# A transformer trunk on eight cores: the first two weight units in contiguous pieces, with the work behind them reordered

### Which function is being tuned?

```python
hn = rms_norm(h, norm_mix_pre[layer])          # h = x, layer 0
z = jax.nn.gelu(hn @ w_in + b_in)              # w_in: 1024 x 4096
u, v = jnp.split(z, 2, axis=-1)
v = layer_norm(v, ln_g, ln_b)
...                                            # gating, w_out, SwiGLU, attention, SwiGLU
```

### What was edited?

- Units 0 and 1 are laid out in memory piece by piece: quarters of unit 0 (256 KB) and halves of unit 1 (512 KB), each contiguous; each is loaded by its own DMA with its own semaphore, and its rounding waits for that piece alone.
- TensorE's 20 transposes behind those of x become 6, with 4 more behind the first piece's two products. The low product of piece 0 (and 2) comes behind the high products of piece 1 (and 3).
- ScalarE: the own rows' second square moves from ahead of piece 0 to behind unit 1; the bias rounding moves from ahead of unit 2 to behind it.
- VectorE: the low part of x's second half moves behind the last two pieces of unit 0; the bias split moves behind unit 2.

```diff
--- before.py
+++ after.py
@@ -117,7 +117,8 @@
 
 
 WARM_START = 26
-WARM_ROWS = 20
+WARM_ROWS = 6
+WARM_PIECE = 4
 BUSY_NORM = 11
 BUSY_SOFTMAX = 5
 
@@ -310,7 +311,7 @@
     loaded = [sem(f"loaded{r}") for r in range(NR + NR_MORE + NR_FIRST)]
     w_hi, w_lo, unit_done = sem("w_hi"), sem("w_lo"), sem("unit_done")
 
-    first_loaded = sem("first_loaded")
+    first_loaded = [sem(f"first_loaded{e}") for e in range(len(EARLY))]
     piece_hi, piece_lo = sem("piece_hi"), sem("piece_lo")
     x_loaded = {t: sem(f"x_loaded_{t}") for t in tiles}
     b_loaded, b_rounded, b_split, b_zeroed, bias_first = [
@@ -441,10 +442,11 @@
                     sp.wait_ge(w_lo, split(before) + 1)
                 sp.dma_start(raw[r][:, :], weights[i]).then_inc(loaded[r], 16)
 
-            def load_first():
-                for e, landed in enumerate((first_loaded, loaded[0])):
-                    c = slice(e * UNIT // 2, (e + 1) * UNIT // 2)
-                    sp.dma_start(raw[0][:, c], weights[0, :, c]).then_inc(landed, 16)
+            def load_piece(u, p):
+                n = PIECES[u]
+                landed = loaded[u] if p == n - 1 else first_loaded[EARLY.index((u, p))]
+                rows_of = weights[u, p * P // n:(p + 1) * P // n, :].rearrange("r (a c) -> (r a) c", a=n)
+                sp.dma_start(raw[u][:, piece(u, p)], rows_of).then_inc(landed, 16)
 
             def load_spatial():
 
@@ -462,8 +464,10 @@
 
             sp.dma_start(h_own[:, :], x_own).then_inc(x_loaded["o"], 16)
             sp.dma_start(h_halo[:, :], x_halo).then_inc(x_loaded["h"], 16)
-            load_first()
-            for i in range(1, UNITS):
+            for u, n in PIECES.items():
+                for p in range(n):
+                    load_piece(u, p)
+            for i in range(len(PIECES), UNITS):
                 if i == NR + NR_FIRST:
                     load_spatial()
                 if i == NR + 4:
@@ -683,9 +687,10 @@
                         own_pass(XS, 0, WH, 0, [own[p]], BANK, first=0)
                         pe.wait_ge(x_lo, x_before(0, "o", 0) + p + 1)
                         own_pass(XS, 1, WH, 0, [own[p]], BANK)
-                        if p % 2 == 0:
-                            pe.wait_ge(*piece_of(0, p, w_lo, piece_lo))
-                            own_pass(XS, 0, WL, 0, [own[p]], BANK)
+                        if p == 0:
+                            keep_warm(S_BANK, WARM_PIECE)
+                    pe.wait_ge(*piece_of(0, 2 * h, w_lo, piece_lo))
+                    own_pass(XS, 0, WL, 0, [own[2 * h]], BANK)
                     x_there(0, "h")
                     halo_pass(WH, 0, halo[2 * h:2 * h + 2], BANK, first=0)
                     pe.wait_ge(*piece_of(0, 2 * h + 1, w_lo, piece_lo))
@@ -1116,7 +1121,7 @@
                 nc.scalar.activation(halo, halo, ACT.Gelu_apprx_tanh, scale=h_rstd["h"][:, 0:1]).then_inc(act_halo, 1)
 
             def hi_piece(u, p):
-                act.wait_ge(first_loaded if (u, p) in ((0, 0), (0, 1)) else loaded[u], 16)
+                act.wait_ge(loaded[u] if p == PIECES[u] - 1 else first_loaded[EARLY.index((u, p))], 16)
                 c = piece(u, p)
                 nc.scalar.activation(WH[u][:, c], raw[u][:, c], ACT.Copy).then_inc(piece_of(u, p, w_hi, piece_hi)[0], 1)
 
@@ -1150,7 +1155,6 @@
                 act.dma_start(b_raw[32 * q:32 * q + B_SLABS, :], b_slabs).then_inc(b_loaded, 16)
             square_h(0, "o", [0])
             xt_hi(0, "o", 0)
-            square_h(0, "o", [1])
             hi_piece(0, 0)
             hi_piece(0, 1)
             xt_hi(0, "h", 0)
@@ -1159,9 +1163,10 @@
             xt_hi(0, "o", 1)
             hi_piece(1, 0)
             hi_piece(1, 1)
+            square_h(0, "o", [1])
             square_h(0, "h")
+            hi(2)
             round_bias()
-            hi(2)
             round_factors()
             slab_factors(0)
             slab_factors(1)
@@ -1473,13 +1478,13 @@
             lo_piece(0, 0)
             xt_lo(0, "h", 0)
             lo_piece(0, 1)
-            xt_lo(0, "o", 1)
             lo_piece(0, 2)
             lo_piece(0, 3)
+            xt_lo(0, "o", 1)
             lo_piece(1, 0)
             lo_piece(1, 1)
+            lo(2)
             split_bias()
-            lo(2)
             split_factors()
             for i in range(len(PIECES) + 1, NW):
                 lo(i)
@@ -1750,6 +1755,8 @@
         gate_up_units(gate_up[0]), ffn_down_units(down[0]), kv, in_units(w_q), down_units(w_o),
         gate_up_units(gate_up[1]), ffn_down_units(down[1])])
     assert weights.shape == (UNITS, P, UNIT)
+    for u, n in PIECES.items():
+        weights[u] = weights[u].reshape(P, n, UNIT // n).transpose(1, 0, 2).reshape(P, UNIT)
     mix_pre, mix_post = np.asarray(norm_mix_pre), np.asarray(norm_mix_post)
     ffn_pre, ffn_post = np.asarray(norm_ffn_pre), np.asarray(norm_ffn_post)
     gains = np.stack([mix_pre[0], ffn_pre[0], np.asarray(kv_norm), mix_pre[1], ffn_pre[1],
```

### What did one profiled run look like?

How to read it: one execution, slowest core, us unless ns; L and a number is a source line. 1 busy time by engine, 2 the same in 40 slices (tenths; PEclk the granted TensorE clock), 3 DMA queues, 4 the chain that set the end, 5 groups by cost and what they waited for, 6 DMA issues and landing times.

```text
span 454.0 us, 5351 instructions; the slowest of 8 cores (449.2 to 454.0 us)
## 1 busy us (share of the span) xinstructions
PE 437.0 (96%) x2041; PEld 349.5 (77%) x2041; DVE 339.6 (75%) x368; ACT 281.1 (62%) x339; POOL 33.9 (7%) x53
## 2 busy tenths in 40 slices
PE   7899999999999999999999999999798999999994
PEld 7588887776887787888888888867566788888883
DVE  2759689999446969667666664479838999999882
ACT  3888655552536786565655635486556997777751
POOL 3302020000010600000000000130000100000000
PEclk9999999999999999999999999999969999999999
DMA  8999969856442499866567665520997799999931
GB/s 194 345 341 336 328 238 279 289 220 224 160 174 92 175 284 292 311 215 248 191 195 253 211 245 213 182 94 28 292 339 262 255 314 329 352 341 341 349 134 46
DMA packets 16957, 110.19 MB, mean 243 GB/s; under 512 B 2506, under 2 KB 2506, under 8 KB 4388
## 3 DMA queue, kind: packets, MB, share of 16 engines
q1 hardware_dynamic: 16740, 109.78, 71.4%
q10 hardware_dynamic: 192, 0.07, 0.1%
HBM read 109.32 MB, written 0.52 MB: 242 GB/s over the span
## 4 chain that ended last, share of the span: by engine, by line
PE 73%; DVE 16%; ACT 3%; issue 3%; DMA 2%; POOL 1%; SPq 0%; DVEq 0%; POOLq 0%; ACTq 0%
PE ps L584 48%; PE ps L591 18%; DVE WL L1324 6%; DMA raw<-weights 2%; PE ps L738 1%; DVE u_own L1463 1%; DVE XS L1341 1%; PE ps L716 1%; PE ps L884 1%; ACT WH L1028 1%; PE ps L740 1%; DVE v_next L1448 1%; DVE v_own L1453 1%; PE ps L952 1%; PE ps L935 1%
## 5 line engine op out<-in xcount | busy, mean ns | idle before, releaser
L1324 DVE TENSOR_TENSOR WL<-raw,WH 128x2048 fp32r<-128x2048 f32 x94 | 214.0, 2287 | 52.4 <-ACT WH L1028 51.6
L1028 ACT ACTIVATE WH<-raw 128x2048 fp32r<-128x2048 f32 x96 | 183.5, 1916 | 61.3 <-PE ps L584 59.2
L584 PE MATMUL ps<-WH,XS 128*128 128x512 f32 x480 | 121.1, 393 | 1.1 <-ACT WH L1121 1.0
L584 PEld LDWEIGHTS ps<-WH,XS 128*128 128x128 f32 x480 | 89.1, 188 | 20.4 <-ACT WH L1121 1.2
L584 PE MATMUL ps<-WL,XS 128*128 128x512 f32 x240 | 65.3, 391 | 1.1 <-DVE WL L1405 1.1
L584 PE MATMUL ps<-WH,HS 128*128 128x512 f32 x240 | 59.6, 390 | 0.0
L584 PEld LDWEIGHTS ps<-WL,XS 128*128 128x128 f32 x240 | 45.0, 188 | 11.5 <-DVE WL L1405 2.2
L584 PEld LDWEIGHTS ps<-WH,HS 128*128 128x128 f32 x240 | 44.9, 188 | 9.3
L591 PE MATMUL ps<-WH,XS 128*128 128x512 f32 x152 | 42.7, 400 | 0.1
L591 PE MATMUL ps<-WL,XS 128*128 128x512 f32 x152 | 41.4, 392 | 0.2
L591 PEld LDWEIGHTS ps<-WL,XS 128*128 128x128 f32 x152 | 28.3, 188 | 7.2 <-DVE WL L1324 1.5
(11 more groups left out here) (173 smaller groups left out, 422.8 us busy)
## 6 DMA issues: line engine op xcount, KB each, us to landing
raw<-weights SPq DMA_DIRECT2D x98, 1024.0 KB, 9.7
ln<-ln_gb SPq DMA_DIRECT2D x4, 512.0 KB, 16.2
g_post<-gains SPq DMA_DIRECT2D x4, 512.0 KB, 8.1
raw<-weights SPq DMA_DIRECT2D x2, 512.0 KB, 10.2
h_own<-x_own SPq DMA_DIRECT2D x1, 512.0 KB, 5.9
y<-xn_own SPq DMA_DIRECT2D x2, 256.0 KB, 2.1
h_halo<-x_halo SPq DMA_DIRECT2D x1, 256.0 KB, 7.1
ws<-ws_first SPq DMA_DIRECT2D x1, 256.0 KB, 21.2
```

The costliest lines, as they stand in the source:

```text
L584: mm = nc.tensor.matmul(dst, own_part(x, k, part), w[split(u) % NW][:, slot * width:(slot + 1) * width], start=k == first, stop=k == last)
L1028: nc.scalar.activation(WH[split(i) % NW][:, :], raw[r][:, :], ACT.Copy).then_inc(w_hi, 1)
L1324: nc.vector.tensor_tensor(WL[split(i) % NW][:, :], raw[RAW[i][0]][:, :], f(WH[split(i) % NW][:, :]), ALU.subtract).then_inc(w_lo, 1)
```

### How fast was the old version?

| | before |
|---|---|
| time, median of 3 | 455.56 us (455.51 to 468.27) |
| time of the profiled execution | 455.8 us |
| its span, slowest core (core 3) | 454.0 us (all cores: 449.2 to 454.0) |
| granted TensorE clock, core 3 | 0.991 |
| TensorE busy | 437.0 us, 96% of the span |
| VectorE, ScalarE, GpSimd busy | 339.6, 281.1, 33.9 us |
| DMA | 110.19 MB, mean 243 GB/s |

### What did the forecast say?

The prediction took TensorE's waits in the opening for weights to land and be split as the bound; gains of about 1.5 us or 0 to 0.3 us, by GpSimd's spread, were weighed to 0.8 us: 454.8 us, range 453.3 to 456.8.

### Did it help?

New time over old: 1.0364, so slower.

| | before | changed |
|---|---|---|
| time, median of 5 | 457.8 us (455.51 to 468.27) | 472.36 us (468.95 to 473.51) |
| ratio | | 1.0364, interval 1.0288 to 1.044: slower |
| time of the profiled execution | 455.8 us | 472.36 us |
| its span, slowest core | 454.0 us | 470.6 us (all cores: 466.2 to 470.6) |
| granted TensorE clock by core | 0.991 to 0.999 | 0.921 to 0.935 |

In all five executions of the changed kernel at least two cores had a mean clock under 0.94, and the slowest core took 467.1 us or more. The ratio compares executions in which the two dies agree; for the changed kernel these are the two in which all eight cores ran at the lower clock.

A forecast was written before the change was run, and what follows sets the result against it.

The forecast's parts named there:

- The first piece lands 1 to 1.5 us sooner: Opening, unit 0: quarters instead of halves land the first piece an estimated 1 to 1.5 us sooner, with TensorE free.
- The low pieces come sooner, slab 0 alone could end 2 us earlier: Unit 0: moved square and low x piece advance low pieces about 2 us more; slab 0 could end before 23.67 us.
- GpSimd's chain of both statistics may come behind the low split of unit 2: End of slab 0: if GpSimd's last spread misses slipping ahead, TensorE passes near 23.4 to 24 us, gain 0 to 0.3.
- If TensorE passes near 21.5 us, it waits about 1 us for unit 3: After slab 0, spread ahead of the split: unit 3's rounding stands behind the factors; gain about 1.5 us.
- Sum: 0.8 us gained: Whole opening: both cases of GpSimd's last spread, gain about 1.5 us or 0 to 0.3 us, weighed to 0.8 us.
- From 24 to 40 us it is busy without a gap: TensorE after the opening: no gaps from 24 to 40 us, so whatever it gains before should be carried on.
- The strongest way to the other side: GpSimd's doubled chain ends only near 25.5 us, TensorE starts unit 2 1.8 us later than before: 457.3 us.

### Why was the prediction wrong?

The prediction was 454.8 us, between 453.3 and 456.8; measured were 472.36 us against 457.8, ratio 1.0364 (1.0288 to 1.044).

**The main cause** is TensorE's clock. With the new order TensorE works without a gap from about 12 us up to the fall, where each core of the kernel before stands idle for 1.0 to 1.5 us between 12 and 18 us, and at 17.8 to 19.5 us the granted clock fell from 1.00 to 0.81 on all eight cores and came back near 180 us. A product of 512 columns then takes 0.2625 instead of 0.227 us. From 24 to 178 us core 7 did 608 products and transposes (292 and 316), where core 3 of the kernel before did 689 (339 and 350): 81 at 0.227 us are 18 us, which is the lengthening of the span, 454.0 to 470.6, and what the opening gained. That much the traces show. That the missing pause is what makes the fall frequent rests on one added wait: with the 20 warming transposes back in the changed kernel, 15 of 24 pairs of neighbouring cores fell, in 6 of 6 executions (a pair counts as fallen when its mean clock is under 0.95; an execution has four); with TensorE also held back for 1 to 2 us before unit 1, none of 40 did in ten executions, and that kernel took 454.86 us. These two ran on different chips. On one and the same chip the wait alone, added to the changed kernel, took the executions with a fallen pair from 7 of 12 to 3 of 10, which points the same way and is too few to settle it.

The fall is a matter of odds. On the first chip of the later runs 5 of 12 executions of the changed kernel had none and a median of 454.09 us, inside the predicted range; in the result all five had one. By medians of all executions it was 469.07 against 455.77 us on that first chip, so the change loses there too.

**The steps of the prediction, one by one.**

- *The first piece lands 1 to 1.5 us sooner as it has half the bytes.* About right. In the mean over eight cores it is rounded at 8.6 us (8.9 in a second trace of the changed kernel) instead of 10.7. With only the loads of before put back it was 9.9 us, so some 1.0 to 1.3 us belong to the quarters; the rest is no larger than what traces with the same loads differ by (9.9 to 10.7 us).
- *The low pieces come sooner, slab 0 alone could end 2 us earlier.* Right, and a little more: the transposes behind slab 0 start at 20.3 instead of 22.9 us in the mean.
- *GpSimd's chain of both statistics may come behind the low split of unit 2.* Both cases came, core by core. On seven of the eight cores the last spread began ahead of that split and took 0.34 us (on the slowest core 0.06 us ahead), where on the slowest core before it took 2.37 us beside it; on one core it began 0.20 us behind the split and took 2.29 us, and the transposes started at 21.40 us, about 1.1 us behind the mean. In a second execution, in which one pair had fallen, it was six and two.
- *If TensorE passes near 21.5 us, it waits about 1 us for unit 3: gain about 1.5 us.* From 23.67 to 21.5, less 1, is 1.2 and not 1.5. The wait did not come: the slowest core had no gap from 12 to 100 us, and on the six cores of that second execution that kept the clock the only wait between 24 and 100 us was one of 0.3 or 0.4 us, on two of them, for a VectorE result of another kind and not for unit 3.
- *Sum: 0.8 us gained.* Of the right size: the five executions of the changed kernel without a fall had a median of 454.09 us, ratio 0.9971 (0.9952 to 0.999), which is 1.3 us, within 0.5 to 2.2. Of the 2.3 us by which the transposes behind slab 0 came sooner in the profiled execution of that run, 1 us did not reach the slowest core; where it went was not followed.
- *"From 24 to 40 us it is busy without a gap, so what TensorE gains before that should be carried on".* This is the step that failed. It takes for granted that a busy TensorE does the same work in each microsecond whatever went before. In 24 to 40 us it was busy for all 16 us again and did 63 instead of 71 products. The clock had no term in the sum, and none in the range.
- *The strongest way to the other side was a late GpSimd chain, 457.3 us.* It came on one core of eight only, far from 25.5 us (with the loads of before put back on all eight, where TensorE waited up to about 2 us for it); and the true one was not named, though there was a trace of it: of the three times of before, 455.56, 468.27 and 455.51, the one in the middle is as long as a kernel with a fallen pair (467.6 to 468.7 us in four of the six such executions of the kernel before). The stakes were to be read there: a change in the opening could make the rare case the common one.

The Trainium skill, in "TensorE: Matmul & The Clock Gate", part 1 (the section "Seeing it yourself"), tells of a peak-current limiter that takes the clock of a die to 13/16, 1.95 GHz, when three or more of its cores run dense matmuls. The value agrees: 0.81 was granted. By that page an all-core kernel of this kind should run at 0.81 as a rule; in the profiled execution of the kernel before all eight cores kept 1.00 up to 300 us, so the measurement decides, and the question for such a kernel is what sets the fall off.

**What else was ruled out.** The missing warming transposes: with the 20 put back the fall came in 6 of 6 executions, and the kernel before with 6 instead of 20 took 455.96 us, ratio 1.0011 (0.9987 to 1.0036). The quarter loads and the contiguous layout, as what the fall needs: with the loads of before in the changed kernel, 5 of 6 executions had fallen pairs, at a median of 474.68 us. Pure chance: the changed kernel had fallen pairs in 12 of 17 executions in all, the kernel before in 8 of 38 of the two chips of the experiments, and by its times in 2 of 5 beside the result.

**What stays open.** Why a pause of 1 to 2 us at 15 to 17 us should protect the long stretch of unbroken work behind it, and how late the pause has to come. The kernel before is without a gap from 18 to 100 us as well, and in most executions the clock does not fall; and in the kernel before with fewer transposes one core had no gap from about 11 us on and kept 1.00 from 16 us on (it was at 0.50 for some 3 us before that). Which part of the new order matters, on TensorE, ScalarE or VectorE, was not taken apart. Whether the size of the step, the cores doing it at one time, or the work of the other engines sets it off was not tried. Nor was the place of the fall traced in the few executions of the kernel before that had one; in four of six the fallen cores had a mean clock of 0.943, which two pairs of the changed kernel had too, where its others had 0.92 to 0.936; so it seems to last less long there.

### What carries over to other kernels?

A kernel with all cores of the chip on dense matmuls can lose more by how it enters its sustained stretch than it can gain in its opening: here 1.3 us of gain against some 17 us of lower clock. Look at the granted clock of each core and at the outliers among the times before a change to the opening is trusted, and judge such a change by how many executions keep the clock, not by the best one. If taking the last waits out of an opening brings a lower clock, one short wait put back just ahead of the sustained work is worth a trial: here it cost 0.8 us in the executions without a fall (454.9 against 454.1 us on the same chip), and it kept the clock in seven of ten executions, and with the 20 transposes, on another chip, in ten of ten.

### What did the runs show of the hardware?

- The granted clock of 0.81 is neither of TensorE's two levels, 1.2 and 2.4 GHz. It came on pairs of neighbouring cores, in any number from one pair to four, and not on whole dies: the page of the Trainium skill named above has the limiter act on a die as a whole, and eight cores with one pair fallen (cores 4 and 5 at 0.932, the others at 0.985 to 0.999) show otherwise.
- In all 18 fallen cores of the four traces with a fall it lasted 159 to 162 us (worked out from the clock in windows of 1 us): it began at 17.8 to 20.2 us and was given back at 177.5 to 180.6 us, and the two cores of a pair agree to 0.1 us. TensorE went on working: in the changed kernel core 7 was busy for all of 100 to 182 us and for 117.4 of the 118 us behind, at 1.00. So in these traces it was not held as long as the load lasted. It is not always so: in three executions without a trace, one each of the kernel before (510.81 us), the changed kernel with the pause (509.39) and the one with the loads of before (513.9), one or two pairs had a mean clock of 0.807 to 0.819 over the whole span.
- At 0.81 of the clock a product of 512 columns took 0.2625 us, which is 512 columns at 13/16 of 2.4 GHz; at full clock it took 0.227, more than 512 / 2.4 GHz = 0.213. So at full clock these float32r products do not come as fast as one column in each clock would give, and the lower clock costs 16% and not 23%. What sets the interval at full clock is not shown.
- GpSimd's spread of 64 x 96 values took 0.34 us when it began 0.06 us ahead of a low split on VectorE, and 2.37 us when it began 0.12 us behind the start of one. In the traces of all eight kernels, eight cores each, there is no exception: where it began ahead of the first whole low split (35 cores) it took 0.34 us, and where it began behind its start (29 cores) it took 1.92 to 2.46 us and ended 0.19 to 0.21 us behind that split's end. So it was held to the end of the split, and such a step on GpSimd is best placed so that it begins in a gap of VectorE.
